# The last sub-layer in three blocks of tokens, with its down-projection weights held in SBUF

## The diff under test

- The last sub-layer's tokens go in blocks of 512, 256 and 256, with a third set of store semaphores.
- Each of its 8 w_down chunks is loaded once and read by all three blocks. Chunk 7 goes through a slot; 0 and 1 go into `h0`, 2 to 6 into `x0`, whose context tokens are stored by then. GpSimd starts these seven loads at steps 9 to 18 of the last up-projection (`DOWN_AT`).
- The last norm is (x - mean) * rstd in place of x * rstd + (-mean * rstd), in `last_norm` on VectorE, with the mean's square there too in place of ScalarE; subtractions run two chunks ahead of the products with rstd.

```diff
-    return [(0, 512), (512, 512)] if (l, h, which) == LAST else [(0, 1024)]
+    return [(0, 512), (512, 256), (768, 256)] if (l, h, which) == LAST else [(0, 1024)]
...
     def down(l, h):
-        return [(("dn", l, h, b, d), ("pr", l, h, "ffn", b, d))
-                for b in range(len(blocks_of(l, h, "ffn"))) for d in range(8)]
+        if (l, h, "ffn") == LAST:
+            return [(("dn", l, h, 7), ("pr", l, h, "ffn", 2, 7))]
+        return [(("dn", l, h, d), ("pr", l, h, "ffn", 0, d)) for d in range(8)]
...
+DOWN_AT = {9: 0, 10: 2, 11: 1, 12: 3, 14: 4, 16: 5, 18: 6}
...
+    def down_at(d):
+
+        if d < 2:
+            return hh[0][:, :, :].rearrange("p c t -> p (c t)")[:, DFF * d:DFF * (d + 1)]
+        x0 = xs_[0][:, :, :].rearrange("p c t -> p (c t)").bitcast(BF16)
+        return x0[:, DFF * (d - 2):DFF * (d - 1)]
...
         if (l, h, which) == LAST:
-            return bank(4 + b), bank(6 + b)
+            return bank(4 + b % 2), bank(6 + b % 2)
...
     def wslot(*name):
+        if name[0:3] == ("dn", 1, 1) and name[3] < 7:
+            return down_at(name[3])
         return slots[SLOT_OF[name]]
...
-            for t in range(0, n, 512):
-                mm(s1[:, t:t + 512], onesD, zab[:, t:t + 512], start=True, stop=True)
+            for t in range(0, n, m):
+                ins = mm(s1[:, t:t + m], onesD, zab[:, t:t + m], start=True, stop=True)
+            ins.then_inc(*C.inc("pe_done", "st1", l, h, which, b))
...
-                                ins = mm(out[:, t:t + 512], w[:, w0 + 128 * kc:w0 + 128 * kc + 128],
-                                         src[:, kc, t0 + t:t0 + t + 512], start=kc == 0, stop=kc == nK - 1)
+                                ins = mm(out[:, t:t + m], w[:, w0 + 128 * kc:w0 + 128 * kc + 128],
+                                         src[:, kc, t0 + t:t0 + t + m], start=kc == 0, stop=kc == nK - 1)
...
-            act.wait_ge("st", *K)
-            act.wait_ge("n", *norm_before(K), 7)
-            activate(rs, st_out(l, h, which, b)[0], AF.Square).then_inc(*C.inc("act_done", "m2", *K))
+            if (l, h, which) != LAST:
+                act.wait_ge("st", *K)
+                act.wait_ge("n", *norm_before(K), 7)
+                activate(rs, st_out(l, h, which, b)[0], AF.Square).then_inc(*C.inc("act_done", "m2", *K))
...
+        def last_norm(b):
+
+            K = LAST + (b,)
+            t0, n = blocks_of(*LAST)[b]
+            rs, nm = rstd_sb[:, t0:t0 + n], nmr_sb[:, t0:t0 + n]
+            s1, s2 = st_out(*K)
+            xs = [xs_[1][:, d, t0:t0 + n] for d in range(8)]
+            dve.wait_ge("st1", *K)
+            dve.wait_ge("n", *norm_before(K), 7)
+            ts(nm, s1[:, 0:n], -1.0, None, ALU.mult, ALU.bypass).then_inc(*C.inc("dve_done", "nmean", *K))
+            dve.wait_ge("nmean", *K)
+            tt(rs, nm, nm, ALU.mult).then_inc(*C.inc("dve_done", "m2", *K))
+            dve.wait_ge("m2", *K)
+            dve.wait_ge("st", *K)
+            stt(rs, rs, -1.0, s2[:, 0:n]).then_inc(*C.inc("dve_done", "var", *K))
+            yield
+            for i in range(10):
+                if i < 8:
+                    tt(xs[i], xs[i], nm, ALU.add).then_inc(*C.inc("dve_done", "xc", *K, i))
+                    yield
+                if i > 1:
+                    dve.wait_ge("rstd", *K)
+                    dve.wait_ge("xc", *K, i - 2)
+                    tt(xs[i - 2], xs[i - 2], rs, ALU.mult).then_inc(*C.inc("dve_done", "n", *K, i - 2))
+                    yield
...
-                norm = post_norm(l, h, which, b)
+                norm = last_norm(b) if (l, h, which) == LAST else post_norm(l, h, which, b)
...
+        def load_down(d):
+
+            if d < 2:
+                pool.wait_ge("up", 1, 0, NHC - 1, 1)
+            else:
+                for c in range(DFF * (d - 2) // (2 * T), (DFF * (d - 1) - 1) // (2 * T) + 1):
+                    pool.wait_ge("stored", 0, c)
+            pool.e.dma_start(out=down_at(d), in_=w_down[1, d]).then_inc(*C.inc("down%d_in" % d, "w", "dn", 1, 1, d))
...
                 weights("up", l, h, min(c + 1, NHC - 1), 1)
+                if (l, h) == (1, 1) and c in DOWN_AT:
+                    load_down(DOWN_AT[c])
...
-        for b in range(2):
+        for b, (t0, n) in enumerate(blocks_of(*LAST)):
             for c in range(8):
-                t0 = 512 * b
                 sp.wait_ge("y", 1, 1, "ffn", b, c)
-                sp.e.dma_start(out=y_out[:, c, T + t0:T + t0 + 512], in_=xs_[1][:, c, t0:t0 + 512]).then_inc(
-                    *C.inc(("y1%dh_out" if b else "y1%d_out") % c, "stored", 1 + b, c))
+                sp.e.dma_start(out=y_out[:, c, T + t0:T + t0 + n], in_=xs_[1][:, c, t0:t0 + n]).then_inc(
+                    *C.inc(("y1%d_out", "y1%dh_out", "y1%dq_out")[b] % c, "stored", 1 + b, c))
```

More of the change, by code:

```diff
@@ L181 @@
 NORMS = [(0, 0, "mix", 0), (0, 1, "mix", 0), (0, 0, "ffn", 0), (0, 1, "ffn", 0), (1, 0, "mix", 0), (1, 1, "mix", 0),
-         (1, 0, "ffn", 0), (1, 1, "ffn", 0), (1, 1, "ffn", 1)]
+         (1, 0, "ffn", 0), (1, 1, "ffn", 0), (1, 1, "ffn", 1), (1, 1, "ffn", 2)]
+DOWN_AT = {9: 0, 10: 2, 11: 1, 12: 3, 14: 4, 16: 5, 18: 6}
 def norm_before(K):
-    return NORMS[NORMS.index(K) - (2 if K == NORMS[-1] else 1)]
+    return NORMS[-4] if K[0:3] == LAST else NORMS[NORMS.index(K) - 1]
 def norm_of_input(l, h, which):
@@ L318, in wc_pair, with pr_out @@
         return (3 * c + part) % 4
-    def pr_out(l, h, which, d):
+    def pr_out(l, h, which, d, n):
         if (l, h, which) == LAST:
-            return bank(d % 4)
+            return bank(d % 4, n)
         return pair(d % 2)
@@ L340, in emit @@
     names += ["y%d%d_out" % (h, c) for h in range(2) for c in range(8)]
-    names += ["y1%dh_out" % c for c in range(8)]
+    names += ["y1%dh_out" % c for c in range(8)] + ["y1%dq_out" % c for c in range(8)]
+    names += ["down%d_in" % d for d in range(7)]
     names += ["nk%d_out" % i for i in range(2)] + ["nv%d_out" % i for i in range(2)]
@@ L494, in stats @@
             s1, s2 = st_out(l, h, which, b)
-            claim([4 + b, 6 + b] if n == 512 else [4, 5, 6, 7], ("var", l, h, which, b))
+            m = min(n, 512)
+            claim([4 + b % 2, 6 + b % 2] if n <= 512 else [4, 5, 6, 7], ("var", l, h, which, b))
             pe.wait_ge("cbf")
             pe.wait_ge("zab", l, h, which, b)
-            for t in range(0, n, 512):
-                mm(s1[:, t:t + 512], onesD, zab[:, t:t + 512], start=True, stop=True)
+            for t in range(0, n, m):
+                ins = mm(s1[:, t:t + m], onesD, zab[:, t:t + m], start=True, stop=True)
+            ins.then_inc(*C.inc("pe_done", "st1", l, h, which, b))
             pe.wait_ge("sab", l, h, which, b)
-            for t in range(0, n, 512):
-                ins = mm(s2[:, t:t + 512], onesD, sab[:, t:t + 512], start=True, stop=True)
+            for t in range(0, n, m):
+                ins = mm(s2[:, t:t + m], onesD, sab[:, t:t + m], start=True, stop=True)
             ins.then_inc(*C.inc("pe_done", "st", l, h, which, b))
@@ L520, in project @@
                         continue
-                    if n == 512:
+                    if n <= 512:
                         claim([d % 4], ("z", l, h, which, b, d))
@@ L524, in project @@
                         claim([2 * (d % 2), 2 * (d % 2) + 1], ("z", l, h, which, b, d))
-                    out = pr_out(l, h, which, d)
+                    out = pr_out(l, h, which, d, n)
+                    m = min(n, 512)
                     if which == "mix":
@@ L528, in project @@
                     else:
-                        name, w0 = ("dn", l, h, b, d), 0
+                        name, w0 = ("dn", l, h, d), 0
                     w = wslot(*name)
@@ L563, in first_two @@
                         claim([d], ("z", *LAST, 0, d))
-                    pe.wait_ge("w", "dn", 1, 1, 0, d)
+                    pe.wait_ge("w", "dn", 1, 1, d)
                     for kc in range(k0, k1):
                         pe.wait_ge("act", 1, 1, kc)
-                        ins = mm(bank(d), wslot("dn", 1, 1, 0, d)[:, 128 * kc:128 * kc + 128], actT[:, kc, 0:512],
+                        ins = mm(bank(d), wslot("dn", 1, 1, d)[:, 128 * kc:128 * kc + 128], actT[:, kc, 0:512],
                                  start=kc == 0, stop=kc == NHC - 1)
@@ L1261, in post_norm @@
                     out(d)
-                elif (l, h, which) != LAST and d > 0:
+                elif d > 0:
                     dve.wait_ge("h", *K, d - 1)
@@ L1265, in post_norm @@
                 yield
-            if (l, h, which) not in ((1, 0, "ffn"), LAST):
+            if (l, h, which) != (1, 0, "ffn"):
                 dve.wait_ge("h", *K, 7)
                 out(7)
+        def last_norm(b):
[22 more added lines that the diff above has]
+                    yield
         def total_sums(l, h, which, b, t0, n):
@@ L1292, in project @@
                         dve.wait_ge("xagain", d)
```

(13 more changed lines are left out.)

## The computation

```python
def layer_norm(x, g, b):
    mu = jnp.mean(xf, axis=-1, keepdims=True)
    xc = xf - mu
    var = jnp.mean(xc * xc, axis=-1, keepdims=True)
    y = xc * lax.rsqrt(var + EPS) * g + b

def conv_ffn(h, w_up, conv_w, w_down):           # D_MODEL 1024, D_FF 2816
    u = conv3_centred(h @ w_up, conv_w)
    a, g = jnp.split(u, 2, axis=-1)
    return (jax.nn.silu(g) * a) @ w_down

def post_norm_residual(x, out, gate, g, b):
    return layer_norm(DEEPNORM_ALPHA * x + gate[:, None, :] * out, g, b)

# in each of the two layers, for xp (context) and xs (latent):
    fs = conv_ffn(modulate(xs, sh2_s, sc2_s), w_up[l], conv_f[l], w_down[l])
    xs = post_norm_residual(xs, fs, g2_s, ln_g[l, 1], ln_b[l, 1])
```

## Where the time went without the edit

| | |
|---|---|
| time, median of 3 (us) | 1558.64 (1557.7 to 1560.13) |
| profiled execution: time / span of the slowest core (us) | 1559.79 / 1558.2 |
| TensorE busy, share of span | 1428.0 us, 92% |
| VectorE busy | 1045.9 us, 67% |
| ScalarE busy | 655.3 us, 42% |
| GpSimd busy | 484.2 us, 31% |
| chain that ended last: TensorE / VectorE | 76% / 10% |
| window 1480 to 1500 us: TensorE busy, DMA share | 20.00 of 20.00 us, 1.02 |
| window 1540 to 1559 us: TensorE busy, VectorE busy | 0.00 us, 12.22 us of 19.00 |
| last product of the down-projection ends (chain) | 1535.88 us |

### Profiler output for the unedited kernel

One profiled execution on the slowest core, in us unless ns is written; L12 is line 12 of the kernel. 1 busy time (PEld: TensorE's weight loads), 2 busy tenths in 40 slices (PEclk: granted clock), 3 DMA queues, 4 the chain that ended last, 5 costly groups with the idle time before them and its releaser, 6 DMA issues.

```text
span 1558.2 us, 21811 instructions; the slowest of 8 cores (1553.0 to 1558.2 us)
## 1 busy us (share of the span) xinstructions
PE 1428.0 (92%) x8144; PEld 667.7 (43%) x8144; DVE 1045.9 (67%) x1078; ACT 655.3 (42%) x724; POOL 484.2 (31%) x379
## 2 busy tenths in 40 slices
PE   0477989889999999999999999999999999999994
PEld 0234544454444444444444444444444444444441
DVE  0126853476877687999623876877999525999547
ACT  0234478883444333555411333234555313444323
POOL 1013702212444532344422004004434322344431
PEclk9989989979999999999999999999999999999997
DMA  9975626796454643545655435434445643666793
GB/s 180 217 171 100 103 35 110 112 153 155 76 81 71 103 71 54 78 73 81 94 78 80 75 50 93 74 54 69 72 77 81 99 65 57 112 114 117 111 166 109
DMA packets 39767, 150.77 MB, mean 97 GB/s; under 512 B 5360, under 2 KB 7920, under 8 KB 39408
## 3 DMA queue, kind: packets, MB, share of 16 engines
q0 software_dynamic: 29584, 124.14, 51.1%
q1 hardware_dynamic: 10080, 25.24, 5.3%
HBM read 264.05 MB, written 9.44 MB: 176 GB/s over the span
## 4 chain that ended last, share of the span: by engine, by line
PE 76%; DVE 10%; ACT 4%; issue 3%; DMA 3%; SPq 3%; DVEq 0%; ACTq 0%
PE psall L375 76%; DVE convr L1011 3%; DMA x<-xT 3%; ACT convr L765 3%; SPq L1599 2%; DVE x L1011 2%; DVE convr L1014 1%; ACT x L765 1%; DVE actr L1011 1%; DVE convr L1120 1%; DVE x L1014 1%; DVE convr L1020 0%; ACT rstd L765 0%; DVE rstd L1014 0%; PE psall L629 0%
## 5 line engine op out<-in xcount | busy, mean ns | idle before, releaser
L375 PE MATMUL psall<-h,slot 128*128 128x512 bf16 x3840 | 845.3, 380 | 6.0 <-DVE convr L1011 2.5
L375 PEld LDWEIGHTS psall<-h,slot 128*128 128x128 bf16 x3840 | 373.1, 98 | 453.3 <-issue 16.0
L1014 DVE SCALAR_TENSOR_TENSOR convr<-psall,vec,convr 128x1023 f32<-128x1023 f32 (+1 forms) x352 | 447.4, 1279 | 72.9 <-ACT convr L765 53.3
L375 PE MATMUL psall<-actr,slot 128*128 128x512 bf16 x1664 | 360.8, 379 | 3.7 <-DVE actr L1011 3.7
L765 ACT ACTIVATE convr<-psall,vec 128x1024 f32<-128x1024 f32 x176 | 196.1, 1114 | 302.3 <-POOL actr L1495 176.0
L375 PEld LDWEIGHTS psall<-actr,slot 128*128 128x128 bf16 x1664 | 162.7, 98 | 200.5 <-issue 4.7
L1014 DVE SCALAR_TENSOR_TENSOR x<-psall,dv,x 128x1024 f32<-128x1024 f32 (+1 forms) x80 | 85.3, 1068 | 210.4 <-PE psall L375 210.4
L1495 POOL TENSOR_TENSOR actr<-convr 128x1024 bf16<-128x1024 f32 x88 | 208.5, 2369 | 9.0 <-ACT convr L765 5.4
L765 ACT ACTIVATE convr<-x 128x1024 f32<-128x1024 f32 (+1 forms) x72 | 69.2, 962 | 275.3 <-DVE x L1014 262.1
L1486 POOL DMA_DIRECT2D slot<-w_up x88 | 51.5, 585 | 391.0 <-PE psall L375 370.6
L1011 DVE TENSOR_TENSOR x<-x,rstd 128x1024 f32<-128x1024 f32 (+1 forms) x144 | 168.1, 1174 | 4.3
(11 more groups left out here) (76 smaller groups left out, 663.8 us busy)
## 6 DMA issues: line engine op xcount, KB each, us to landing
slot<-w_up POOLq DMA_DIRECT2D x88, 512.0 KB, 6.0
slot<-w_down POOLq DMA_DIRECT2D x40, 704.0 KB, 7.7
slot<-w_ada POOLq DMA_DIRECT2D x32, 768.0 KB, 9.9
x<-xT SPq DMA_DIRECT2D x24, 512.0 KB, 29.5
slot<-w_conv POOLq DMA_DIRECT2D x16, 768.0 KB, 7.9
slot<-w_out POOLq DMA_DIRECT2D x16, 512.0 KB, 6.0
yT<-x SPq DMA_DIRECT2D x8, 512.0 KB, 4.0
yT<-x SPq DMA_DIRECT2D x16, 256.0 KB, 2.1
```

Of the source, the lines that this page charges most:

```text
L375: return pe.e.matmul(*a, **k)
L1014: return dve.e.scalar_tensor_tensor(out=out, in0=in0, scalar=scalar, in1=in1, op0=op0, op1=op1)
```

## Measured

About level: a run takes 0.48% less time than it did.

| | before | with the change |
|---|---|---|
| time, median (us) | 1558.64 | 1551.44 (1551.15 to 1552.94) |
| ratio to before | 1 | 0.9952, interval 0.9939 to 0.9964 |
| span of the slowest core (us) | 1558.2 | 1551.4 |
| last product of the down-projection ends | 1535.9 | 1538.9 |
| from there to the end | 22.3 | 12.5 |

The kernel is 7.2 us faster. The last product comes later than before, and the tail behind it is 9.8 us shorter. In some executions the cores of one die run at a lower granted clock and the time is longer; the ratios leave these out.

What follows compares the result with a forecast made beforehand. TensorE was taken to set the pace until its last product, and VectorE and ScalarE the tail behind it. Sum: 1558.6 - 10.3 (tail) + 0.7 (rate of finer products) + 1.5 (hand-overs) = 1550.5 us, range 1547 to 1554.5.

Steps and rivals of the forecast that it cites:

- the shorter tail behind the last product: After TensorE's last product: with 256 tokens left, the tail falls from 22.3 us to about 12 us, -10.3 us.
- the 13 operations: Normalising in the tail: 13 VectorE operations stay, at 0.35 us each, 4.6 us in place of 11.3 us.
- the stages before them: Sum, statistics and rstd in the tail, ahead of the normalising operations: shrink from some 7.6 us to about 4.5 us.
- the last scale and store: End of the tail: shrinks by 0.5 us with 256 tokens left.
- 0.61 us per operation on 512 tokens: VectorE in the tail: each operation falls from about 0.61 us, start to start, to about 0.35 us.
- The finer products: Last down-projection: 352 products of 256 columns need a weight load for every 256, +0.3 to +1.4 us.
- The saved reload: w_down loads: holding the chunks brings nothing by itself, since TensorE did not wait for the reload.
- The strongest way to slower: Seven loads under the up-projection outrun five slots of lead; TensorE waits some 13 us, time 1562 us; slower had chance 0.03.
- The hand-over: Between blocks: VectorE's last sums come near 1520.5 us, TensorE wants them near 1519.2; with the first hand-over, +1.5 us.

## Afterwards

### Why the prediction was right, and which term was too small

The forecast was 1550.5 us in a range of 1547 to 1554.5; the time is 1551.44 us, 7.2 us less than before.

**The main cause is the shorter tail behind the last product: 12.5 us in place of 22.3.** Only two statistics products run on TensorE there, so VectorE's and ScalarE's operations are paid in full. With the weights held and the new norm but blocks of 512 and 512 the tail was 18.1 us and the ratio 0.9970; going on to blocks of 256 took it to 12.5 us. On that path 4.2 us come from the norm's order and 5.6 us from halving the last block; on the other path, blocks first, halving takes 7.0 us (22.3 to 15.3) and the order 2.8. The order's 4.2 us are not only the three operations that run under ScalarE's rstd steps: the 16 operations on 512 tokens also took 9.71 us in place of 11.26, as none of them any longer needs the one issued just before it.

The prediction said a fall of 10.3 us; it was 9.8. Its parts came as forecast, 4.45 us for the 13 operations against 4.6, and 4.6 us for the stages before them against 4.5; the 0.5 us that it took off the last scale and store did not come (3.5 us after, 3.4 before). Its 0.61 us per operation on 512 tokens is not what the 16 operations before took, 11.26/16 = 0.70 us; it is the step of the new order, and the sum came out because it set the 13 new steps against the whole 11.3 us.

**The finer products cost little, as forecast.** 352 products of 256 columns were put at +0.3 to +1.4 us. They took 0.109 us each against 0.108 us for half of a product of 512: +0.4 us. The weight loads, 98 ns each, stay hidden behind them.

**The saved reload brought nothing, as forecast.** With the weights held and everything else as before, the ratio was 1.0006 (0.9996 to 1.0015). It is a condition, though: three blocks that each reload w_down took 1580.92 us, with 20.7 us of waits for it. The prediction said only the first half.

**The strongest way to slower did not come.** It was that seven w_down loads under the up-projection outrun the lead that five weight slots give. The DMA share rose to 1.03 and a w_down load landed in 15.1 us and not 7.5, yet TensorE was busy 25.00 of 25.00 us in every window from 1325 to 1475 us.

**The hand-over was the term that was mis-sized.** At a hand-over TensorE goes from one block to the next and needs VectorE's sums for the statistics products. The prediction said that VectorE, normalising 512 tokens inside a block of 256, would bring its last sums near 1520.5 us against TensorE's need near 1519.2, and put both hand-overs at 1.5 us. The sums came at 1521.7 us, TensorE was ready at 1519.0, and the two waits were 2.7 + 0.2 = 2.9 us. The direction was right and the size half. The prediction compared three norm operations, 2.96 us, with TensorE's step of 2.4. Those three took only 2.42 us, beside a GpSimd sum of 256 elements in place of 512, but a chunk also needs its residual (0.47 us) and its sum (0.42 us), and the whole chunk cost VectorE 3.27 us. That is 0.31 us more per chunk than was compared; an estimate over the four such steps of the block is 1.2 us, most of the 1.4 us that the second hand-over cost beyond the forecast. With the statistics products of the second block issued one chunk later, nothing else changed, all but 0.2 us of that wait was gone and the time was 1549.56 us, on another occasion and with a ratio (0.9942) whose interval overlaps that of the change.

The account closes: -9.8 us tail, +2.9 us hand-overs, +0.4 us rate, +0.2 us for a second set of statistics products, and -0.5 us by which the stretch began earlier in that execution: -6.8 us, the difference of the spans. The last term is not the change's: TensorE was as much ahead at 1305.0 us (1305.5 before), when none of the moved loads had started. So part of the closeness of 1550.5 and 1551.44 is luck: the terms miss by 1.8 us together (tail 0.5, hand-overs 1.4, the second statistics 0.2, rate -0.3), and 0.9 us of that is made up by this earlier start and by the medians differing 0.4 us more than the spans.

**What the prediction did not see is that the parts are not a sum.** It counted the norm's order in the tail alone. But with the old norm and the three blocks the kernel was slower than before, ratio 1.0036 (1.0007 to 1.0066), though its tail was 7 us shorter: its block stretch, from the second block's first product to the last product, grew from 38.6 to 48.9 us. There VectorE idles 3.27 us for rstd at the start of the first small block, when the new norm gives it three subtractions and the next chunk's work; the backlog ends in a wait of TensorE of 5.58 us and 22 products in 4.72 us in place of 2.56, at a granted clock of 0.54. Moving that kernel's statistics products two chunks later did not save it: the ratio was 1.0011 (1.0002 to 1.0020), and TensorE's wait behind the last product grew from 1.33 to 6.27 us. With three blocks the new order earns 48.9 - 42.1 = 6.8 us in the blocks and 15.3 - 12.5 = 2.8 us in the tail. Of these 9.6 us the spans, 1558.6 and 1551.4 us, show 7.2, as the execution with the old norm began its second block 2.4 us earlier.

### What to carry to other kernels

Work behind the last product is paid in full, so cut the last block small and put what does not need the slow statistic ahead of it; but count per chunk what the second engine does, with its contended durations, against the first engine's shorter step. If it is behind, issue the dependent products a step later where it can catch up; where its chunks cost as much as the first engine's to the end, the wait only moves behind the last product. Put two operations of which one needs the other apart. A reload that costs nothing now can still be what forbids smaller blocks.

### What the runs showed of the hardware

- Three VectorE operations on 512 elements from two SBUF inputs took 1.89 us with GpSimd idle and 2.42 us with one GpSimd sum of 256 elements beside them.
- A VectorE operation on 512 elements started 0.79 us after one whose result it needed, and 0.60 us after one whose result it did not need: 16 operations took 11.26 us where every second one needed the one before it, and 9.71 us where none did.
- After 2.32 us of idle TensorE went on at full rate, 22 products in 2.56 us; after 5.58 us they took 4.72 us, at a granted clock of 0.54 in that stretch. In the reloading kernel 22 products took 4.23 us after a wait of 2.73 us, with many such waits before it.
- At a DMA share of 1.03 a 704 KB load of w_down landed in 15.1 us in place of 7.5, and a w_up load in 7.2 us in place of 6.1, with no idle time on TensorE.
